# TensorE multiplies constants into an unused PSUM bank ahead of one norm and between RWKV chunks

### Which function is being tuned?

```python
def rmsnorm(x, g):
    xf = x.astype(jnp.float32)
    y = xf * lax.rsqrt(jnp.mean(xf * xf, axis=-1, keepdims=True) + RMS_EPS)
    return (y * g.astype(jnp.float32)).astype(x.dtype)

def rwkv7_recurrence(S0, r, w, k, v, a_vec, b_vec):
    def step(S, inp):
        r_t, w_t, k_t, v_t, a_t, b_t = inp
        sa = jnp.einsum('bhvk,bhk->bhv', S, a_t)
        S = S * w_t[:, :, None, :] + sa[..., None] * b_t[:, :, None, :] + v_t[..., None] * k_t[:, :, None, :]
        return S, jnp.einsum('bhvk,bhk->bhv', S, r_t)
...
def trunk(x, p, pos, ev_states, od_states, W):
    h = x
    for li in range(DEPTH):
        g = W['norm_g'][li]
        xn = rmsnorm(h, g[0])
        # mix = RWKV-7 and mLSTM (layer 0) or retention (layer 1) of xn, then an output projection
...
        h = h + rmsnorm(mix, g[1])
        f = jnp.square(jax.nn.relu(rmsnorm(h, g[2]) @ W['ffn_up'][li])) @ W['ffn_down'][li]
        h = h + rmsnorm(f, g[3])
        h = h + jax.nn.sigmoid(h @ W['ple_gate'][li]) * (p[li] @ W['ple_proj'][li])
...
```

### What was edited?

A helper puts `count` fp32 matmuls of 256 columns of constants (the identity against part of a mask) into a bank that nobody reads then. It is called with ten matmuls on TensorE ahead of the wait for `y` in chunks 1 to 3, for the first half of the heads only (bank W), and with fourteen between `pe_postnorm(pe, 0)` and `pe_prenorm(pe, 1)` (bank 6).

```diff
+        def keep_busy(pe, bank_, count):
+
+            for _ in range(count):
+                pe.matmul(ps[:, bank_, 0:256], C("ident"), con[:, CON["tri16"][0]:CON["tri16"][0] + 256],
+                          start=True, stop=True)
+
...
                     if g:
+                        if h == 0:
+                            keep_busy(pe, W, 10)
                         after(rd, "y", 1)
...
             pe_postnorm(pe, 0)
+            keep_busy(pe, 6, 14)
             pe_prenorm(pe, 1)
```

### Where does the old version spend its time?

How to read it: one execution, slowest core, us unless ns; L and a number is a source line. 1 busy time by engine, 2 the same in 40 slices (tenths; PEclk the granted TensorE clock), 3 DMA queues, 4 the chain that set the end, 5 groups by cost and what they waited for, 6 DMA issues and landing times.

```text
span 2144.1 us, 39908 instructions
## 1 busy us (share of the span) xinstructions
PE 1970.9 (92%) x16899; PEld 1803.4 (84%) x16899; DVE 1000.6 (47%) x1493; ACT 672.8 (31%) x928; POOL 73.5 (3%) x82
## 2 busy tenths in 40 slices
PE   8988887888597999999899999999999799999989
PEld 7967775777275999999899976666999699999978
DVE  6547662555604432343266655555642543244244
ACT  4222214233113332332242123335432342233222
POOL 0000000111000000000100000000001000000000
PEclk9989986899688999999999999999999899999999
DMA  5302101000220222222313234544322122222221
GB/s 197 97 30 79 40 22 42 3 2 3 101 101 29 88 89 88 95 92 89 108 50 118 91 105 166 197 158 176 101 97 88 49 89 89 94 92 88 91 96 60
DMA packets 44751, 187.01 MB, mean 87 GB/s; under 512 B 5481, under 2 KB 5993, under 8 KB 39273
## 3 DMA queue, kind: packets, MB, share of 16 engines
q1 hardware_dynamic: 44648, 185.53, 25.2%
HBM read 160.48 MB, written 25.03 MB: 87 GB/s over the span
## 4 chain that ended last, share of the span: by engine, by line
PE 85%; DVE 10%; ACT 3%; issue 2%; DMA 0%; POOL 0%; POOLq 0%; DVEq 0%; SPq 0%; ACTq 0%
PE ps L2136 52%; PE ps L2019 7%; PE ps L1681 3%; PE ps L332 3%; PE ps L727 3%; PE ps L2084 1%; DVE h_a L1909 1%; PE ps L2094 1%; PE ps L2078 1%; PE ps L350 1%; DVE free L414 1%; PE ps L1705 1%; PE ps L1667 1%; PE ps L2074 1%; DVE rb L369 1%
## 5 line engine op out<-in xcount | busy, mean ns | idle before, releaser
L2124 DVE TENSOR_TENSOR w_low<-slot,w_high 128x1024 fp32r<-128x1024 f32 x240 | 293.5, 1224 | 495.4 <-ACT w_high L2120 495.3
L2120 ACT ACTIVATE w_high<-slot 128x1024 fp32r<-128x1024 f32 x240 | 254.0, 1060 | 800.6 <-PE ps L2136 708.1
L2136 PE MATMUL ps<-x_high,w_high 128*128 128x260 f32 x1600 | 322.7, 283 | 0.4 <-issue 0.4
L2136 PE MATMUL ps<-x_high,w_low 128*128 128x260 f32 x1600 | 322.4, 283 | 0.0
L2136 PE MATMUL ps<-x_low,w_high 128*128 128x260 f32 x1600 | 321.9, 283 | 0.0
L2136 PE MATMUL ps<-hidden_high,w_low 128*128 128x260 f32 x1536 | 309.5, 283 | 0.0
L2136 PE MATMUL ps<-hidden_high,w_high 128*128 128x260 f32 x1536 | 309.4, 283 | 0.0
L2136 PE MATMUL ps<-hidden_low,w_high 128*128 128x260 f32 x1536 | 309.0, 283 | 0.0
L2136 PEld LDWEIGHTS ps<-x_high,w_high 128*128 128x128 f32 x1600 | 247.2, 189 | 1.1 <-issue 0.8
L2136 PEld LDWEIGHTS ps<-x_high,w_low 128*128 128x128 f32 x1600 | 246.7, 188 | 0.0
L2136 PEld LDWEIGHTS ps<-x_low,w_high 128*128 128x128 f32 x1600 | 245.9, 188 | 0.0
(11 more groups left out here) (555 smaller groups left out, 2633.5 us busy)
## 6 DMA issues: line engine op xcount, KB each, us to landing
slot<-in_w SPq DMA_DIRECT2D x240, 512.0 KB, 3.9
h_a<-in_rst SPq DMA_DIRECT2D x16, 1024.0 KB, 5.0
out_rst_o<-h_a SPq DMA_DIRECT2D x16, 1024.0 KB, 3.9
slot<-in_w SPq DMA_DIRECT2D x2, 2048.0 KB, 8.4
h_a<-in_x SPq DMA_DIRECT2D x4, 520.0 KB, 5.3
h_a<-in_x SPq DMA_DIRECT2D x1, 2080.0 KB, 7.7
out_y<-h_a SPq DMA_DIRECT2D x8, 260.0 KB
con<-in_con SPq DMA_DIRECT2D x1, 2062.0 KB, 15.9
```

What stands on the lines that cost most here:

```text
L2120: nc.scalar.activation(wh[c % 2], raw[c % 4], ACT.Copy).then_inc(s_wh, 1)
L2124: nc.vector.tensor_tensor(wl[c % 2], raw[c % 4], wh[c % 2].bitcast(F32), ALU.subtract).then_inc(s_wl, 1)
L2136: mm = pe.matmul(ps[:, 2 * par + hf, 0:HALF], w[c % 2][:, at], y(kt, hf), start=(start and kt == 0 and w is wh and y is x), stop=(stop and ...
```

### What were the times without the change?

| what | value |
|---|---|
| time, median of 3 runs | 2142.13 us (2136.95 to 2145.76) |
| the profiled execution: time | 2145.92 us |
| the profiled execution: span | 2144.1 us |
| TensorE busy in matmuls | 1970.9 us (92%), 16899 records |
| VectorE busy | 1000.6 us (47%) |
| ScalarE busy | 672.8 us (31%) |
| GpSimd busy | 73.5 us (3%) |
| mean granted TensorE clock | 0.94 |
| chain of work that ended last | TensorE 85%, VectorE 10%, ScalarE 3%, issue 2% |

### Faster or slower?

About level: a run takes 0.39% more time than it did.

| kernel | median | lowest and highest | runs |
|---|---|---|---|
| before | 2142.06 us | 2136.95 to 2151.10 us | 20 |
| changed | 2150.31 us | 2145.34 to 2156.54 us | 20 |

The ratio of changed to before is 1.0039, with a 95% interval of 1.0031 to 1.0047: the change costs 8.25 us between the medians, 6.6 to 10.1 us by the interval. The forecast was 2146 us, 2136 to 2153; the time lies in the range and on the forecast side, at about twice the forecast loss.

What follows compares the result with a forecast made beforehand. Where the change acts, the prediction took TensorE to wait on VectorE. To the 2142 us before it added 4 us for three chunk boundaries and 0 for the norm: about 2146 us, range 2136 to 2153 us.

Steps and rivals of the forecast that it cites:

- The price of a boundary: Between chunks: ten constants last 4.4 us, kn starts 3.9 us later, kkn 2.4 us later, grams an estimated 1.4 us later.
- the clock would fall again: Between chunks: TensorE still idles some 4.7 us before the grams, so the clock falls again, only later.
- The rival, that the clock holds and each boundary gains: Clock holds over the shortened gap, each boundary gains 1.4 us net; with 1 us at the norm, 2137 us.
- the bound of 2.8: In the rival, the most by which 5.7 us of matmuls behind a boundary's gap shrink: 2.8 us.
- the norm gives nothing: Norm: fourteen constants take 6.2 us, fit the 7.53 us wait; VectorE paces the sum of squares; counted as 0.
- the 1 us that the prediction allowed as the most: Norm's sum of squares: with its last twelve records at full clock, the end comes at most about 1 us earlier.
- 4 us in all: Chunk boundaries: a loss of 1.4 us at each of three, added to the time of the kernel before.

### Why was the prediction right in its side and half as large as the loss?

The prediction said that the change frees no time, because all it could give is a faster clock, and that it would cost about 4 us, because the constants stand ahead of the wrong wait. The measured loss is 8.25 us (ratio 1.0039, 1.0031 to 1.0047). That the time still lies in the stated range, 2136 to 2153 us, is owed to its width, which was taken from the spread of single runs, and not to a term for what was missed.

The names, for the boundary between two chunks of the RWKV recurrence: y is VectorE's last step of a chunk, kn the next chunk's first product on TensorE, kkn VectorE's first use of kn, and the grams are TensorE's second group of products. The ten constants stand between the last product of a chunk and the wait for y, ahead of kn.

**The main cause is that the ten constants ahead of the wait for y delay kn, which VectorE needs next.** TensorE waited only 0.51 us there; the long wait, 6.48 us, lies behind kn. With the ten, kkn starts 5.11 us after y in place of 2.79, and the grams 10.20 us after y in place of 8.78. Four runs show that the loss comes with this delay, and not with the constants as such. With kn held back by a wait and no constants at all the grams came 2.67 us later at the first boundary, and the kernel took 2151.75 us against 2141.97. With twenty constants it took 2161.84 us: at the first boundary the grams came 14.52 us after y. With four, which end before VectorE asks for kn, it took 2141.31 us, no difference. With the same ten put behind kn it took 2139.55 us against 2142.82, so the place alone turned the loss of 7.7 us that the ten make by themselves into what seems a gain. The delay at the grams is not the whole of the loss, though: over three boundaries it adds up to 4.2 us of 7.7 with the ten alone, 17.2 of 19.9 with twenty, and 8.0 of 9.8 with kn held, where the interval, 7.5 to 14.1 us, leaves open whether anything exceeds the delay.

**The price of a boundary was right.** The prediction estimated that kn would start 3.9 us later, that VectorE's kkn would be 2.4 us later, and that it would make up some of that, since it had waited for ScalarE anyway, leaving 1.4 us at the grams. Measured, VectorE is 2.32 us later (5.11 less 2.79); its two waits for ScalarE, 0.61 and 0.28 us, are gone, which leaves 1.43 by this sum; the three boundaries grew by 1.40, 1.42 and 1.41 us, 4.23 us together.

**That the clock would fall again was right.** The prediction expected no gain, because the shortened idle time would still let the clock fall before the grams. With the ten, TensorE's idle time behind kn shrank from 6.48 to 4.70 us, and the windows show the clock at 0.50 when the grams start, as before. The work between the grams and the next y, three chunks together, took 106.1 us with the ten (136.65 less the boundaries' 10.19, 10.20 and 10.20) and 106.0 us with the fourteen alone (132.33 less three times 8.79): no gain. In the profiled execution of before it is 107.3 us (133.61 less 8.79, 8.78 and 8.79), so single executions differ by over 1 us there. The Trainium skill, "TensorE: Matmul & The Clock Gate", section "Why this matters for your kernels", advises to avoid long idle gaps between bursts of matmuls so that the throughput doesn't drop. The trace agrees that idle time goes ahead of the drop, and adds that a shorter gap of 4.70 us did not prevent it here. The advice does not cover all that the runs show: with the ten behind kn the clock also fell, at the first boundary, when the two idle stretches ahead of the fall had lasted only 0.51 and 0.53 us.

**The rival, that the clock holds and each boundary gains, came true in part, and only in another place.** With the ten behind kn, where two of the three boundaries lost no time (at the second the grams came 1.3 us later), the clock did not hold, but it was back at full speed before the grams, and the same three stretches took 99.8 us (127.48 less 8.79, 10.08 and 8.80) in place of 106.0: about 2.1 us gained per chunk, under the bound of 2.8. The whole kernel gained 3.3 us, and the interval of its ratio, 0.9974 to 1.0000, just reaches no difference.

**That the norm gives nothing was right.** The fourteen alone took 2142.62 us against 2142.82, ratio 1.0003 (0.9993 to 1.0013). They fit into the wait, though in 7.89 us, not the 6.2 that full clock would give. From ScalarE's square root behind the norm's first matmul to the one behind its sum of squares the norm took 24.36 us before and 23.41 with the change, the 1 us that the prediction allowed as the most; but 23.40 us also appears with four constants between the chunks and none at the norm, and 24.33 with the fourteen alone. The two values go with the clock of the last steps, which the fourteen do not decide.

**The step that failed is the term "4 us in all": it was the price up to the grams at three boundaries, and everything behind them was counted as zero.** In the traces the three chunks cost 3.0 us (136.65 against 133.61) to 4.3 us (against 132.33 with the fourteen alone), and the stretch from the last y to the norm's first square root, whose code is the same, another 2.5 to 2.7 us (125.57 against 123.04 and 122.88). Together that is 5.6 us against the kernel before and 7.0 against the fourteen alone, where the interval gives 6.6 to 10.1. In that stretch the 16 transpose records took 3.41 us in place of 2.31 and the first products for the single sample tokens 1.98 in place of 1.08. The rows of before, then of the changed kernel, TensorE's timeline and the windows:

```profile
562.31 2.31 PE L938 MATMUL ps<-con,slot 128*128 128x128 f32 x16
568.13 1.08 PE L1101 MATMUL ps<-xg,h_b 8*64 8x512 f32 x4 [2.55 <-DVE xg L1007]
562.00:564.00 2.00, 2.00 (x15) 1.92 (x14) 0.65 (x1) 1.44 (x1) 0.00 (x0) 0.72 0.00 0
...
562.84 3.41 PE L946 MATMUL ps<-con,slot 128*128 128x128 f32 x16
569.75 1.98 PE L1109 MATMUL ps<-xg,h_b 8*64 8x512 f32 x4 [2.54 <-DVE xg L1015]
562.00:564.00 2.00, 2.00 (x11) 1.75 (x10) 0.55 (x3) 0.92 (x1) 0.00 (x0) 0.50 0.00 0
564.00:566.00 2.00, 2.00 (x12) 2.00 (x10) 1.38 (x2) 0.52 (x1) 0.00 (x0) 0.53 0.00 0
```

The clock was at 0.50 until about 566 us with the change and had risen by 564 before. The kernel with the ten alone shows the same, 125.55 us. But with twenty, or with kn held back, the stretch took 123.43 and 123.15 us. So in these single traces it goes with where the clock's rises and falls meet the work, not with the delay as such. From the norm's second square root to the end, again the same code, the changed kernel's trace took 1453.5 us and that of before 1451.2; the other six lie between 1451.2 and 1454.3, the highest being that of the ten alone. Why both stretches were long in both traces with ten ahead of kn stays open; no run isolated it.

### What carries over to other kernels?

Work put into an engine's idle time belongs behind the last instruction that another engine still waits for: look at which wait the filler stands ahead of, here 0.51 us and not the 6.48 us one behind the next product, and compare it with the filler's length. A filler up to the consumer's slack is free (four matmuls here), and all beyond it goes into the chain: ten more cost about 4.3 us at a boundary (14.52 less 10.20). To keep TensorE's clock up is worth only what the matmuls behind it gain, here about 2 us per chunk, so a delay of the chain eats it quickly.

### What did the runs show of the hardware?

The granted clock fell while the constants were running: with the ten behind kn, TensorE was busy all of 414 to 416 us, and the clock fell in that stretch to a mean of 0.75 and then to 0.50, after a stretch (412 to 414) in which it was busy for 0.96 of 2 us and never idle for longer than 0.53 us. Matmuls meant to hold the clock can so run at half of it themselves: ten took 4.58 us at the full clock, 6.27 us in that case, and 7.50 us at the next boundary, where they outlasted the wait that they were to fill.

Code that no kernel changed differed between executions: the first chunk's y starts at 404.67 to 412.13 us in the eight traces. The granted clock differed on the way there: from 140 to 160 us it was 0.66 in the kernel before and 0.97 in the one with the ten alone, whose y came first. The Trainium skill, "TensorE: Matmul & The Clock Gate", section "Part 1: The HAM clock gate", says that the moment at which the clock changes varies from run to run, depending on the phase at the kernel's start. The traces agree in that the clock's rises and falls meet the same code at different places; the norm's two durations, 23.4 and 24.4 us, are an instance. A change of a few microseconds in such a kernel is read from a stretch between two fixed instructions, or from many runs, and not from two spans.
